# Moving the three small experts to positions 1, 4 and 7 of eight

### What is the reference?

```python
y = jnp.zeros(h.shape, jnp.float32)
for e in range(N_EXPERTS):
    y = y + gates[..., e:e + 1] * swiglu(h, w_gate[e], w_up[e], w_down[e])
# swiglu: (silu(h @ w_gate) * (h @ w_up)) @ w_down
```

### What does the change do?

Small experts stand at positions 1, 4 and 7, so the order of capacities is 128, 64, 128, 128, 64, 128, 128, 64. The gathers still run in experts 1, 3 and 5, which are small, large and large now, and are placed behind eight of the eleven tiles instead of eight in a row. The last expert is small: its last tile uses two matmuls per slice and two folds, and its scatter reads 64 slots.

```diff
-        TURN_AT[len(TILES) - 3, 2] = NB - 1
+        TURN_AT[len(TILES) - 2, 1] = NB - 1
...
-            for r in range(KC):
-                USES[tile_no(0, e * FB + 2) + r] = ("gather", (e + 1) // 2, r)
+            for r, at in enumerate((0, 1, 3, 4, 5, 7, 8, 10)):
+                USES[tile_no(0, e * FB + 2) + at] = ("gather", (e + 1) // 2, r)
...
-        SMALL, SCOLS, SCAP = (1, 3, 5), slice(1, 6, 2), P // 2
+        SMALL, SCOLS, SCAP = (1, 4, 7), slice(1, 8, 3), P // 2
...
-            FOLD_AT[tile_no(0, (e + 1) * FB + 2), 2] = [(u[-1], 2), (u[-1], 3)]
+            if e < STORED:
+                FOLD_AT[tile_no(0, (e + 1) * FB + 2), 2] = [(u[-1], 2), (u[-1], 3)]
...
-            for n, rank in ((1, 3), (2, 1), (3, 4), (4, 2)):
-                own.done(g.memset(rank_at[:, n:n + 1], float(rank)), pool_own if n < 4 else gb_ok)
+            for n, rank in ((1, 3), (2, 4), (3, 1), (4, 5), (5, 6), (6, 2)):
+                own.done(g.memset(rank_at[:, n:n + 1], float(rank)), pool_own if n < 6 else gb_ok)
...
-                    mm(ps[:, bank, :], selT[:, e % 2, t, :], ye_hi[:, cs], start=True, stop=False)
-                    mm(ps[:, bank, :], selT[:, e % 2, t, :], ye_lo[:, cs], start=False, stop=True).then_inc(es_mm, 1)
+                    slots = slice(0, SCAP)
+                    mm(ps[:, bank, :], selT[slots, e % 2, t, :], ye_hi[slots, cs], start=True, stop=False)
+                    mm(ps[:, bank, :], selT[slots, e % 2, t, :], ye_lo[slots, cs], start=False, stop=True).then_inc(es_mm, 1)
...
-                        last = split_mm(ps[:, 6 + n_, :], (hsplit[:, q % 2, k, 0, :], hsplit[:, q % 2, k, 1, :]),
-                                        (whi[:, kk, cs], wlo[:, kk, cs]), False, k == QB - 1)
+                        if (k, n_) == (3, 1):
+                            fold(FOLD[q, 2], ps[:, 6, :])
+                        mm(ps[:, 6 + n_, :], both_parts(hsplit[:, q % 2], k), whi[:, kk, cs], start=False, stop=False)
+                        last = mm(ps[:, 6 + n_, :], both_parts(hsplit[:, q % 2], k), wlo[:, kk, cs], start=False, stop=k == QB - 1)
...
+                    fold(FOLD[q, 3], ps[:, 7, :])
...
-                        highs(NHALF, NHALF + AHEAD)
-                        result(EXPERTS - 1, n_)
+                        highs(NHALF, NHALF + 1)
+                        act.wait_ge(dn_mm, pas * EXPERTS + EXPERTS)
+                        correction(fold_at(q, 2), 6)
+                        result(EXPERTS - 1, n_, (0,))
+                        made(n_)
+                        correction(fold_at(q, 3), 7)
+                        result(EXPERTS - 1, n_, (1,))
+                        highs(NHALF + 1, NHALF + AHEAD)
```

More of the change, by code:

```diff
@@ L2130, in silu, with result @@
                     A(hbuf[:, q % 2, :], ps[:, q % 2, :], ACT.Silu).then_inc(e_silu, 1)
-                def result(e, n_):
-                    for h in range(2):
+                def result(e, n_, halves_=(0, 1)):
+                    for h in halves_:
                         cs = slice(h * BLK, (h + 1) * BLK)
@@ L2166, in _ @@
                     if n_ == len(TILES) - 2:
+                        turned_hidden(n_, 1)
                         continue
                     if n_ == len(TILES) - 1:
-                        highs(NHALF, NHALF + AHEAD)
-                        result(EXPERTS - 1, n_)
+                        highs(NHALF, NHALF + 1)
[6 more added lines that the diff above has]
+                        highs(NHALF + 1, NHALF + AHEAD)
                         continue
@@ L2887, in _ @@
                     if n_ == len(TILES) - 2:
+                        turned_low(n_, 1)
                         continue
```

### What did one profiled run look like?

The page is one execution under the profiler, slowest core; times in us unless marked ns, Lnnn a source line. Parts: engine busy times, 40 slices in busy tenths (PEclk is TensorE's granted clock), DMA queues, the critical chain, the costliest instruction groups (busy, mean ns, idle before and its releaser), DMA issues.

```text
span 1552.6 us, 26272 instructions
## 1 busy us (share of the span) xinstructions
PE 1497.5 (96%) x10395; PEld 1266.2 (82%) x10395; DVE 1233.6 (79%) x1174; ACT 1023.3 (66%) x1055; POOL 158.1 (10%) x208
## 2 busy tenths in 40 slices
PE   9999999999999989899999999988999989999998
PEld 7879999999878976688876788766888767888886
DVE  5575655543699475689999998999989999998889
ACT  4775434432255352477798887988877998877775
POOL 4366200000200460000000000000000000000200
PEclk9999999999999999999999999999999999999999
DMA  7206555544240034299999999999999999999995
GB/s 264 94 2 216 170 183 166 187 163 139 86 163 1 10 106 178 103 387 369 385 410 402 409 410 403 409 410 403 409 409 403 410 404 407 410 403 401 407 402 199
DMA packets 143758, 438.35 MB, mean 282 GB/s; under 512 B 10451, under 2 KB 11475, under 8 KB 143636
## 3 DMA queue, kind: packets, MB, share of 16 engines
q1 hardware_dynamic: 142012, 430.82, 72.9%
q0 software_dynamic: 1584, 5.77, 0.9%
q10 hardware_dynamic: 40, 0.08, 0.0%
HBM read 431.92 MB, written 4.72 MB: 281 GB/s over the span
## 4 chain that ended last, share of the span: by engine, by line
PE 68%; DVE 13%; DMA 9%; issue 5%; ACT 5%; DVEq 0%; ACTq 0%; SPq 0%; POOL 0%; POOLq 0%
PE ps L1572 12%; PE ps L1574 12%; PE ps L1573 12%; PE ps L867 7%; PE ps L869 7%; PE ps L868 7%; DMA raw_w<-in_moe_w_down 5%; DVE wsplit L2799 4%; DMA raw_w<-in_moe_w_gate 3%; ACT wsplit L2080 2%; PE ps L1453 2%; PE ps L1621 1%; PE ps L1142 1%; PE ps L1132 1%; DVE arena L2501 1%
## 5 line engine op out<-in xcount | busy, mean ns | idle before, releaser
L2799 DVE TENSOR_TENSOR wsplit<-raw_w,wsplit 128x2048 fp32r<-128x2048 f32 x336 | 760.9, 2288 | 62.6 <-ACT wsplit L2080 61.0
L2080 ACT ACTIVATE wsplit<-raw_w 128x2048 fp32r<-128x2048 f32 x336 | 642.6, 1921 | 119.1 <-PE ps L1574 62.2
L1572 PE MATMUL ps<-wsplit,xsplit 128*128 128x512 f32 x560 | 221.8, 396 | 0.6 <-DVE wsplit L2799 0.5
L1574 PE MATMUL ps<-wsplit,xsplit 128*128 128x512 f32 x560 | 218.5, 390 | 0.0
L1573 PE MATMUL ps<-wsplit,xsplit 128*128 128x512 f32 x560 | 218.3, 390 | 0.0
L1609 PE MATMUL ps<-wsplit,xsplit 128*128 128x512 f32 x336 | 136.0, 405 | 5.2 <-DVE wsplit L2799 5.1
L2403 DVE TENSOR_TENSOR ffn_lo<-ffn_raw,ffn_hi 128x2048 fp32r<-128x2048 f32 x42 | 95.2, 2295 | 54.9 <-ACT ffn_hi L1852 54.7
L1610 PE MATMUL ps<-wsplit,xsplit 128*128 128x512 f32 x336 | 131.7, 392 | 0.0
L869 PE MATMUL ps<-u_hi,ffn_lo 128*128 128x272 f32 x448 | 129.0, 288 | 0.0
L867 PE MATMUL ps<-u_hi,ffn_hi 128*128 128x272 f32 x448 | 128.8, 287 | 0.1
L868 PE MATMUL ps<-u_lo,ffn_hi 128*128 128x272 f32 x448 | 128.9, 288 | 0.0
(11 more groups left out here) (487 smaller groups left out, 2733.5 us busy)
## 6 DMA issues: line engine op xcount, KB each, us to landing
raw_w<-in_moe_w_gate SPq DMA_DIRECT2D x114, 1024.0 KB, 12.5
raw_w<-in_moe_w_up SPq DMA_DIRECT2D x112, 1024.0 KB, 13.0
raw_w<-in_moe_w_down SPq DMA_DIRECT2D x112, 1024.0 KB, 12.6
ffn_raw<-in_ffn_w_up SPq DMA_DIRECT2D x14, 1024.0 KB, 5.1
ffn_raw<-in_ffn_w_gate SPq DMA_DIRECT2D x14, 1024.0 KB, 5.2
ffn_raw<-in_ffn_w_down SPq DMA_DIRECT2D x14, 1024.0 KB, 5.1
ffn_raw<-in_attn_w_qkv SPq DMA_DIRECT2D x6, 1024.0 KB, 11.2
ffn_raw<-in_attn_w_o SPq DMA_DIRECT2D x4, 1024.0 KB, 11.6
```

The lines of the kernel that those rows point to most:

```text
L1572: mm(o, x_[0], w_[0], start=first_, stop=False)
L1574: return mm(o, x_[1], w_[0], start=False, stop=last_)
L2080: A(wsplit[:, m % NRING, 0, :], raw_w[:, m % NRAW, :], ACT.Copy).then_inc(w_hi, 1)
L2799: v.tensor_tensor(wsplit[:, m % NRING, 1, :], raw_w[:, m % NRAW, :], wsplit[:, m % NRING, 0, :].bitcast(F32), ALU.subtract).then_inc(w_lo, 1)
```

### How fast was the old version?

| | us |
|---|---|
| median of 3 runs | 1554.68 (1552.99 to 1557.07) |
| the profiled execution | 1554.35 |
| its span | 1552.6 |
| TensorE busy in the span | 1497.5 (96%) |
| VectorE busy | 1233.6 (79%) |
| ScalarE busy | 1023.3 (66%) |

### What was predicted before the run?

It took TensorE to bound large experts and VectorE small ones, with transfers setting at least 2.57 us per half tile. 1554.7 - 7.5 - 2 + 8 + 5 + 1.5, minus some 3 us overlap, gave 1556.5 us, range 1545 to 1566.

### Faster or slower?

Change in run time: +1.0%.

The changed kernel took 1569.41 us (median of 4 runs, 1568.18 to 1570.02) against 1554.3 us for the kernel before in the same comparison: ratio 1.010, 95% interval 1.0086 to 1.0113. It is about 15 us slower; the profiled execution has a span of 1567.6 us against 1552.6.

What follows compares the result with a forecast made beforehand.

Steps and rivals of the forecast that it cites:

- the likeliest side: Whole kernel: time within 0.3% of before, chance 0.37, against 0.29 for faster and 0.34 for slower.
- the moved gathers: Large experts: eight gathers, twice, move in from small ones where TensorE had idle time; about 0.5 us each, 8 us cost.
- the four additions in the last expert: Last expert: additions of gathered rows, 4 x 1.30 us, no longer hidden because VectorE now bounds it; 5 us cost.
- overlap between the costs: Whole sum: some 3 us taken off, as the additions can use the lead of the weight ring.
- The main step that failed: Last expert: transfers put at 403 to 410 GB/s, half tile at least 2.57 us; no term for row transfers.
- small experts that starve less after two large ones: Second and third small experts: two large ones ahead fill the weight ring; at best 3 to 4 us each, 7.5 summed.
- one fewer return from a small to a large expert: Order of experts: one return from small to large falls away, gaining 1 to 3 us, 2 in the sum.
- the longer chain of folds at the end: Tail of the last expert: two more copies and folds, partly overlapped, 1.5 us cost.

### Why was the prediction wrong?

The main cause is that work which the order before hid was put where nothing hides it. The kernel took 1569.4 us against 1554.3, and two such places make up more than the loss; gains elsewhere give a part back. (1) The token gathers of experts 4 to 7 moved from small experts into large experts 3 and 5, where TensorE is full. With these matmuls left out, the two experts shrank from 121.6 and 120.7 us to 117.6 and 116.6, 8.1 us; left out of the kernel before, they changed nothing (ratio 1.0005, 0.9992 to 1.0017). (2) The last expert became small, and the gather of result rows and their additions, which a large last expert hid behind TensorE, came onto its path. (That they were hidden is read from the trace of the kernel before, where TensorE is idle for 1.2 us in the whole last expert and never for a weight pass; they were not cut there.) Cut to 64 columns of 1024, both together shortened it from 119.0 to 109.9 us, 9.1 us. A kernel with small experts at 2, 4 and 6, gathers in large experts, but a large last expert as before, was itself slower by a ratio of 1.0077 (1.0053 to 1.0102).

The balance of the two traces by the time each expert keeps TensorE, in us: two large experts with gathers in place of two without, +8.8, the gathers and what the neighbouring experts hand on (121.6 + 120.7 against 116.5 + 117.0); the two earlier small experts together, -1.6 (101.7 + 100.5 against 100.4 + 103.4); the last large and the last small one, +8.5 (117.6 + 119.0 against 103.2 + 124.9); the end after the last weight matmul, +1.3; expert 2 -0.3, the stages ahead -1.8. That is 14.9 of the 15.0 between the spans.

Point by point:

- The prediction gave 1556.5 us, within 0.3% of before, range 1545 to 1566. Both the likeliest side and the range missed: 1569.4. (Its terms as written add up to 1556.7.)
- It charged the moved gathers with 8 us, half a microsecond each. Right: 8.1 us.
- It charged the four additions in the last expert with 5 us. Right in size: cut to 64 columns, at which they still take 0.3 us each, they gave back 3.6 of the 4.0 us of VectorE's time that were cut (twice 2.60 less 0.60).
- It took off 3 us for overlap between the costs, as the additions could use the lead of the weight ring. Wrong: of the 4.0 us cut from the additions all but 0.4 came back, and transfers and additions, 4.4 and 3.6 us alone, gave 9.1 together; the costs did not hide one another.
- **The main step that failed: the row transfers, which fetch the stored results of experts 0 to 6 in the last expert, were left out of the sum.** The prediction said itself that the transfers run at 403 to 410 GB/s and feed a small expert just in time, but it counted only VectorE's additions of the rows and not the 2.1 MB that bring them, which is 5.1 us at 410 GB/s. Cut to 64 columns they gave back 4.4 us. The Trainium skill, "DMA: Bandwidth & Descriptors", section "Issuing engines are not separate DMA queues", says that transfers started by different engines end up on the same 16 DMA engines and interleave; the trace agrees: four gathers issued by GpSimd delayed weights issued by SyncE, with waits of 3.32 and 1.73 us where 0.65 is usual.
- It credited 7.5 us to small experts that starve less after two large ones. That was the second wrong step, in its mechanism: they starved as much as before. Small expert 4 took 100.5 us, 2.9 less than small expert 3 of before, but TensorE was idle in it for 4.5 us of 40 as against 4.4; the last one, after two large experts as well, waited for transfers from about the middle on, with the row gathers cut to 64 columns too; and expert 1 took 1.3 us more, 101.7. With small experts at 2, 4 and 6, each behind a single large one, they were as short (100.6 to 101.0 us). So the 2.9 us did not come from a second large expert ahead; these small experts have in common that they hold no gathers. Leaving out the gathers' matmuls alone gave nothing there, and which other part of them cost the time stays open.
- It credited 2 us to one fewer return from a small to a large expert. Too much: a large expert's stretch behind a large one is 117.6 us; behind a small one it holds that expert's last two half tiles, at 1.81 us instead of 2.72, and should be 115.8, and it is 116.5. A return costs 0.7 us.
- It gave the longer chain of folds at the end 1.5 us. Right for what follows the last weight matmul, which went from 7.0 to 8.3 us. But it missed the turn of the last hidden block within the expert. In a small expert the product of gate and up stands, in VectorE's order, behind the low pass for a tile four half tiles ahead; elsewhere the next expert's tiles cover this, and here there are none. TensorE's matmuls and VectorE's work in the timeline of the changed kernel:

```profile
1546.55 4.48 DVE L2811 TENSOR_TENSOR wsplit<-raw_w,wsplit 128x2048 fp32r<-128x2048 f32 x2
...
1548.48 0.39 PE L1645 MATMUL ps<-wsplit,hsplit 128*128 128x512 f32 x1
1550.95 0.68 DVE L2872 TENSOR_TENSOR arena<-arena,ps 128x512 f32<-128x512 f32 x1
1551.55 2.28 DVE L2811 TENSOR_TENSOR wsplit<-raw_w,wsplit 128x2048 fp32r<-128x2048 f32 x1
1551.69 1.01 PE L1623 MATMUL ps<-ident,arena 128*128 128x128 f32 x4 [2.82 <-DVE arena L2872]
1552.36 0.78 PE L1644 MATMUL ps<-wsplit,hsplit 128*128 128x512 f32 x1
1552.93 0.63 PE L1645 MATMUL ps<-wsplit,hsplit 128*128 128x512 f32 x1
1553.36 0.63 PE L1644 MATMUL ps<-wsplit,hsplit 128*128 128x512 f32 x1
...
1553.78 0.63 PE L1645 MATMUL ps<-wsplit,hsplit 128*128 128x512 f32 x1
```

TensorE waits 2.82 us for that product. The half tile with this wait and the one after it take 5.6 and 3.3 us, where the same two of small expert 4 take 2.6 and 2.2: 4 us. A part of the second one's 1.1 us is the lower clock behind the wait (below). No run changed this order alone, so this part is read from the trace and not tested. With transfers and additions cut to 64 columns, experts 6 and 7 together take 227.5 us against 228.1 for the last small and the last large expert of before: without the work it exposes, the small last expert would be about even, this wait included.

### What carries over to other kernels?

When a stage is moved, list everything that runs beside it on every engine, transfers above all, and ask for each what hid it: cheap neighbours of a stage bound by TensorE (additions, a 2 MB transfer) become its price once that stage is bound by weights or VectorE. Ask of a matmul whether TensorE waits where it stands: here the same sixteen gathers cost 0 us where it did and 8.1 us where it did not. And do not count on a longer run-up: here a second large expert ahead of a small one gave nothing, 100.5 us against 100.6 to 101.0 behind a single one.

### What did the runs show of the hardware?

TensorE's clock did not stay up in the last expert. Its granted share was 1.00, that is 2.4 GHz, from 650.7 us to 1493.8 us of the changed kernel; from 1493.8, 1534.8 and 1551.8 us it was 0.50, 1.2 GHz, for a short stretch each, and once more in the last 2 us. Each fell right behind one of TensorE's three longest waits in the last expert, 3.12, 2.39 and 2.82 us, in half tiles that took 5.23, 4.93 and 5.59 us. In the timeline above matmuls of 512 columns take 0.63 us and start 0.43 apart, where at 1.00 they take 0.39 and start 0.23 apart. The kernel before has no such stretch between 652.6 and 1550.3 us. The Trainium skill, "TensorE: Matmul & The Clock Gate", section "What's actually happening", says that half rate is the state at rest and that activity releases it; the trace agrees, as the three stand where TensorE had its longest waits. How much time this cost was not measured alone. With row transfers and additions cut to 64 columns, the first two stretches were gone and the third, behind the wait at the end, stayed.
